# The five SiLU operations of an A head, dealt to five steps instead of one

## What was changed

The block of SiLU operations at (4, 0), three of the convolved k, q and v and two that evict the gate from PSUM, is broken up: k at (3, 4), q at (3, 5), the first part of the gate at (3, 6), v at (3, 7), the second part of the gate at (4, 0). The waits go along with the operations that need them. In program order each stands behind the step's eviction of the inversion. The operations, shapes and counts stay.

```diff
+    SILU = {(3, 4): ('k', 0), (3, 5): ('q', 0), (3, 6): ('g', 0), (3, 7): ('v', 0), (4, 0): ('g', 1)}
...
-                if h <= 7 and s == 4 and u == 0:
-                    if h >= 1:
-                        e.wait_ge(sem('f2_ps'), FPOS[('tv', h - 1, 1)] + 1)
-                    if h >= 3:
-                        e.wait_ge(sem('f2_fr'), FPOS[('ea', h - 3, 1)] + 1)
-                    for i in range(3):
+
+                if h <= 7 and (s, u) in SILU:
+                    kind, p = SILU[(s, u)]
+                    if kind == 'g':
+                        g = ('g', h, p)
+                        if p == 0 and h >= 3:
+                            e.wait_ge(sem('f2_fr'), FPOS[('ea', h - 3, 1)] + 1)
+                        evac_wait(g)
+                        e.activation(GR[h % 3][:, opart(p)], PS[FBANK[g]][:, 0:HLEN[p]], AF.Silu).then_inc(sem(FBANK[g] + '_fr'), 1)
+                    else:
+                        i = 'kqv'.index(kind)
+                        if i == 2 and h >= 1:
+                            e.wait_ge(sem('f2_ps'), FPOS[('tv', h - 1, 1)] + 1)
                         dst = Y3[i] if i < 2 else VSB
                         c0 = NE if i == 1 else 0
                         e.activation(dst[:, c0:NT], Y3[i][:, c0:NT], AF.Silu)._wait_ge(sem('conv'), 3 * h + i + 1).then_inc(sem('slu'), 1)
-                    for p in range(2):
-                        g = ('g', h, p)
-                        evac_wait(g)
-                        e.activation(GR[h % 3][:, opart(p)], PS[FBANK[g]][:, 0:HLEN[p]], AF.Silu).then_inc(sem(FBANK[g] + '_fr'), 1)
```

## What the kernel has to compute

```python
def mixer(h, grid, init_states, w_in, conv_w, ...):
    proj = h @ w_in
    aqkv, ag, aa, ab, bq, bk, bv, bo, bi, bf = jnp.split(proj, split_idx, axis=-1)
    aqkv = conv_centred(aqkv, conv_w)                     # 3 taps; grid rows apart for latents
    aq, ak, av = jnp.split(jax.nn.silu(aqkv).astype(f32), 3, axis=-1)      # SiLU of q, k, v
    aq = l2norm(aq.reshape(bn, t, H_A, DK_A))
    ak = l2norm(ak.reshape(bn, t, H_A, DK_A))
    ...
    oa_f, sa_f = gated_delta_chunked(aq, ak, av, g[:, :, 0], beta[:, :, 0], s0[:, 0])
    oa_b, sa_b = gated_delta_chunked(flip(aq), ...)
    ya = rmsnorm(oa_f + flip(oa_b), norm_a) * jax.nn.silu(ag.reshape(...)) # SiLU of the gate
```

## Baseline

| | |
|---|---|
| median of 3 runs | 2447.83 us (2447.31 to 2506.47) |
| profiled execution | 2440.88 us, its span 2439.3 us |
| spans of the 8 cores | 2426.9 to 2439.3 us |
| busy: PE / VectorE / ScalarE / GpSimd | 80% / 47% / 36% / 16% |
| chain that ended last, by engine | PE 63%, DVE 13%, issue 9%, DMA 7%, ACT 6% |
| eviction L1016 `cqp<-ps_i` | x320, 176.5 us busy, 319.7 us idle before it, 311.7 of them until PE's L949 |
| inversion matmul L945 `ps_i<-cqp` | x512, 140.4 us busy, 80.4 us idle before it, 78.7 of them until ScalarE's L1016 |

### Profiler output for the unedited kernel

How to read it: one execution, slowest core, us unless ns; L and a number is a source line. 1 busy time by engine, 2 the same in 40 slices (tenths; PEclk the granted TensorE clock), 3 DMA queues, 4 the chain that set the end, 5 groups by cost and what they waited for, 6 DMA issues and landing times.

```text
span 2439.3 us, 39995 instructions; the slowest of 8 cores (2426.9 to 2439.3 us)
## 1 busy us (share of the span) xinstructions
PE 1943.7 (80%) x12660; PEld 1220.6 (50%) x12660; DVE 1135.2 (47%) x3089; ACT 874.5 (36%) x2078; POOL 387.8 (16%) x632
## 2 busy tenths in 40 slices
PE   2246787787878787878988996596799999999993
PEld 0133565655555555655654442144366666566562
DVE  2415557565656565565657778725421111221106
ACT  1124646465555655564634334224311000111000
POOL 0112222222222322222210000011011110111000
PEclk8567768595958677676978986598899999999997
DMA  8983453535354444444454422199467666656552
GB/s 232 154 134 54 65 74 56 91 54 82 56 85 57 73 74 65 71 68 74 70 90 69 65 49 42 32 201 171 70 115 127 106 102 104 101 100 103 98 101 104
DMA packets 109527, 222.10 MB, mean 91 GB/s; under 512 B 9584, under 2 KB 62064, under 8 KB 109328
## 3 DMA queue, kind: packets, MB, share of 16 engines
q0 software_dynamic: 46224, 167.99, 42.9%
q1 hardware_dynamic: 63104, 51.55, 10.1%
HBM read 372.61 MB, written 14.86 MB: 159 GB/s over the span
## 4 chain that ended last, share of the span: by engine, by line
PE 63%; DVE 13%; issue 9%; DMA 7%; ACT 6%; DVEq 1%; POOL 0%; another core or an unknown queue 0%; ACTq 0%; SPq 0%; POOLq 0%
PE ps_f L1600 18%; PE ps_s L1600 12%; PE ps_f L801 11%; PE ps_i L945 5%; DMA wb<-w_ada 3%; PE ps_j L957 3%; PE ps_i L949 3%; DMA x<-xT 2%; DMA wb<-w_out 2%; PE ps_s L907 1%; PE ps_s L906 1%; ACT cqp L1016 1%; DVE oo L1287 1%; PE ps_s L908 1%; PE ps_s L894 1%
## 5 line engine op out<-in xcount | busy, mean ns | idle before, releaser
L801 PE MATMUL ps_f<-hT,wb 128*128 128x512 bf16 (+1 forms) x2240 | 464.2, 351 | 1.4 <-DMA wb<-w_in 1.3
L1016 ACT ACTIVATE cqp<-ps_i 128x512 fp32r<-128x512 f32 (+1 forms) x320 | 176.5, 551 | 319.7 <-PE ps_i L949 311.7
L1600 PE MATMUL ps_f<-yT,wb 128*128 128x256 bf16 (+1 forms) x1536 | 263.0, 330 | 18.7 <-ACT yT L1650 11.5
L801 PEld LDWEIGHTS ps_f<-hT,wb 128*128 128x128 bf16 x2240 | 206.6, 101 | 134.3 <-issue 26.0
L1600 PEld LDWEIGHTS ps_f<-yT,wb 128*128 128x128 bf16 x1536 | 151.0, 99 | 126.1 <-issue 32.8
L1600 PE MATMUL ps_f<-rtb,wb 128*128 128x512 bf16 (+1 forms) x1248 | 209.9, 327 | 0.0
L945 PE MATMUL ps_i<-cqp 128*128 128x128 f32 x512 | 140.4, 365 | 80.4 <-ACT cqp L1016 78.7
L1718 DVE TENSOR_TENSOR rtb<-rl 128x512 bf16<-128x512 f32 (+1 forms) x128 | 66.4, 556 | 274.4 <-ACT rl L1676 274.4
L1600 PE MATMUL ps_s<-yT,wb 128*128 128x512 bf16 (+1 forms) x1024 | 177.9, 332 | 9.9 <-DMA wb<-w_out 9.9
L1353 DVE TENSOR_TENSOR chr<-chr,ps_j 128x256 fp32r<-128x256 f32 x192 | 80.3, 418 | 226.4 <-PE ps_j L957 224.9
L1558 POOL DMA_DIRECT2D wb<-w x136 | 71.7, 528 | 625.8 <-PE ps_f L1600 372.9
(11 more groups left out here) (300 smaller groups left out, 3334.7 us busy)
## 6 DMA issues: line engine op xcount, KB each, us to landing
wb<-w POOLq DMA_DIRECT2D x136, 512.0 KB, 5.2
wb<-w_ada POOLq DMA_DIRECT2D x96, 512.0 KB, 9.2
wb<-w_in POOLq DMA_DIRECT2D x56, 512.0 KB, 7.6
bc<-scr_fm SPq DMA_DIRECT2D x128, 128.0 KB, 8.1
wb<-w_out POOLq DMA_DIRECT2D x32, 512.0 KB, 12.6
x<-xT SPq DMA_DIRECT2D x4, 2560.0 KB, 40.5
st_Cn<-stgb SPq DMA_DIRECT2D x32, 128.5 KB, 2.6
st_delta<-stg SPq DMA_DIRECT2D x64, 64.0 KB, 4.8
```

The costliest lines, as they stand in the source:

```text
L801: ins = e.matmul(PS[bank][:, 0:w], wb(i)[:, kc, :], hT[:, kc, c0:c1], start=kc == 0, stop=kc == 15)
L1016: e.activation(CQP[k % 2][:, 0:w].rearrange("p a d n -> p (a d n)").bitcast(F32R), PS['i'][:, 0:256 * w], AF.Copy)._wait_ge(sem('i_mm'), 6 ...
L1600: ins = e.matmul(PS[BK[j]][:, 0:HLEN[p]], wb(i)[:, kc, :], rhs, start=first and kc == 0, stop=last and kc == 15)
```

## Forecast, written ahead of the run

The inversion was taken as bound by latency, PE waiting for ScalarE's evictions in program order. 2447.8 us less 23 (gap) and 5 (clock) gave 2420 us, with 2399 to 2432 us in 8 of 10 cases.

## On the chip

Faster: a run takes 1.0% less time than it did.

| | before | after |
|---|---|---|
| median | 2447.57 us | 2420.02 us (2419.39 to 2420.9) |
| ratio to before | 1 | 0.9895, 95% interval 0.9882 to 0.9907 |
| spans of the 8 cores | 2426.9 to 2439.3 us | 2407.9 to 2417.8 us |
| busy: PE / VectorE / ScalarE | 1943.7 / 1135.2 / 874.5 us | 1943.8 / 1148.0 / 874.8 us |

The kernel is 1.05% faster by the ratio, between 23 and 29 us; the forecast was 2420 us. A few executions fell in a slower state of their chip (here 2506.47 us, one of the four before), and the medians from here on leave them out. They are 2447.3 against 2420.0 us, 27 us, and 2442.6 against 2416.5 us on the chip of the experiments. PE and ScalarE do the same work in the same busy time. VectorE's busy time on the slowest core grew by 13 us without an instruction more, which the forecast did not have in its sum.

The account below looks back on a forecast made before the run.

Parts of the forecast that it names:

- ScalarE's idle time takes the SiLUs nearly for free: Steps (3, 4) to (4, 0): 7.0 us of ScalarE idle time would take a table load and four SiLUs, about 5 us.
- The size of the gap: PE's idle time behind the SiLU block at (4, 0): 4.09 less 0.78, 3.3 us, in seven heads, 23 us saved.
- GpSimd's squares: Earlier squares on GpSimd would slow VectorE's chain; named only within the slower case, with no term in the sum.
- The clock: Light steps behind the gap: PE's clock falls anyway, some microseconds later, saving perhaps 0.5 to 1 us a head, 5 us in all.
- The table loads: Two table loads of a head stay, as steps (3, 4) to (4, 0) hold no Exp; load back still delays second eviction.
- the way to the other side: Delayed vbt and `uu`, and earlier GpSimd squares, cost 4 us a head more than is saved; then about 2453 us.

## Looking back

### Why the prediction was right

**The main cause.** In slot 4 of each head's eight slots, ScalarE evicts the inversion's products at each of the steps (4, 0) to (4, 4), from PSUM to `cqp`; first, second and third eviction below are those of (4, 0), (4, 1) and (4, 2). ScalarE works in program order, and the five SiLUs with their table load, 5.1 us from 541.97 to 547.07 in the trace before, stood between the first and the second eviction of a chain in which the tensor engine can't go on without the eviction. With the SiLUs moved to steps where ScalarE was idle anyway, the second eviction starts 1.41 us after the first instead of 5.72 us, in each of the seven heads that run beside an inversion. The steps from the third eviction on keep their length (10.25 us to the next slot; 66.3 us for the four slots behind, before and after). Seven times 4.31 us, less 0.63 us given back at the step between the second and the third, is 25.8 us; the kernel gained 1.05%, 27 us by the medians (2447.3 to 2420.0). It is not that the next head's data are ready earlier: with the whole block one step earlier than before, at (3, 7), its squares came earlier still than with the change, and the kernel was 13 us slower than the change.

**That ScalarE's idle time takes the SiLUs nearly for free: right.** The forecast put a table load and four SiLUs, 5 us, into 7.0 us of idle time of the steps (3, 4) to (4, 0). The idle time before the eviction to `uu`, at (3, 6), went from 4.11 to 0.59 us in one head, and the stretch around it, from the last `cqp` eviction of slot 3 to the first of slot 4, takes 8.53 us before and after. The scaling to `vbt` slid by 2.8 us, as said (2.6), and ended 0.9 us before the matmul that reads it. With the whole block put at (3, 7), where it does not fit, the eviction of (4, 0) came 2.3 us later than with the change, and 13.4 of the 26.1 us by which the change beats the kernel before on that chip were lost. With v and the gate left at (4, 0), 2.1 us of work, the second eviction came 1.0 us later, and 3.1 us of the kernel's time were lost, which is within the noise of the two medians. So what counts is neither the number of pieces nor their total, but how far each piece exceeds the idle time at its place.

**The size of the gap: mis-sized.** I took 4.09 - 0.78 = 3.3 us, subtracting the idle time of the matmul one step earlier. That was the wrong baseline. In (4, 0) PE has other work behind the inversion's matmuls (the products of k and q, and the recurrence), and with the second eviction early its next inversion matmul starts with no idle time at all; the whole 4.09 us were removable, and by the starts of the evictions it was 4.31 us. The term was 23 us and measured 30.

**GpSimd's squares: named as a risk, missing in the sum.** The forecast named the earlier squares of k as part of the way to a slower kernel and put nothing for them into the sum. The SiLUs that they need are now done long before, so they start 3.5 to 4.3 us earlier relative to the first eviction, and in five to seven heads of seven they fall on VectorE's addition of the masks. That addition then mostly takes 3.04 us instead of 0.68 us, ScalarE, whose Exps read the sum, waits 0.8 us for it, and the third eviction is late. Averaged over all heads this gave back 0.63 us a head, 4.4 us. With the squares held until the addition was done, the addition took 0.69 us again and the step its old 3.10 us in every head, and the kernel took 2414.5 us beside 2416.5 us for the change, a difference inside the two intervals; from the first to the last eviction the trace has 4.3 us less. In every head the squares stand behind a weight load that GpSimd issues once PE has finished a group of matmuls. In the two heads of core 7 where the addition was not hit, the squares started 0.57 us behind the first eviction instead of 0.13 to 0.24 us ahead of it. In one of them, that group of 16 matmuls ran at the lower clock and took 3.08 us, against 1.91 us in a head that was hit.

**The clock: right that it falls later, wrong that this gives time back.** I gave 5 us to a clock that stays up longer. In the head shown it fell 3.7 us behind the first eviction before, ahead of the matmuls released by the second, and 5.5 us behind it after, so the step from the second to the third eviction now runs at the full clock. It is no shorter for that: 3.10 us at a granted clock of 0.50 before (547.07 to 550.17) and 3.10 us at 1.00 after (535.59 to 538.69), since in this step the next eviction comes behind ScalarE's table load and four Exps. Of the steps behind, none moved by more than 0.1 us. Core 7, before and then after (us, busy time and instructions of PE, weight loads, VectorE, ScalarE and GpSimd, granted clock, DMA share, GB/s):

```profile
547.00:550.20 3.20, 1.94 (x22) 1.89 (x22) 0.77 (x3) 3.17 (x8) 0.73 (x1) 0.50 0.58 115
```

```profile
535.60:538.70 3.10, 2.16 (x32) 1.73 (x31) 1.65 (x6) 3.07 (x7) 1.48 (x1) 1.00 0.39 22
```

Over 54 us of light steps behind that, the granted clock was 0.50 before and 0.51 after (0.5 is the level of 1.2 GHz, of 2.4). Below are two stretches that start 4.6 and 4.4 us behind the first eviction, before and then after (us, PE's and the weight loads' busy time in one line's instructions, granted clock, DMA share, GB/s).

```profile
546.00:600.00 54.00, 3.73 (x96) 3.54 (x96) 0.50 0.53 82
```

```profile
538.60:592.60 54.00, 3.72 (x96) 3.53 (x96) 0.51 0.60 93
```

**The table loads: right that they stay.** Both remain in each head, at 1.28 us. The one back to Exp stands between the second and the third eviction as it did before. With 0.6 us of eviction, 1.28 us of load and four Exps of 0.4 us, which overlap a little, ScalarE is busy for 3.07 of the 3.10 us between the two evictions in the rows above. The Trainium skill, "ScalarE: Activation LUTs", section "What ACT_TABLE_LOAD costs", has about 1283 ns for the load, and the traces agree; it adds a drain of about 1380 ns to every switch. No such drain shows here: in the trace before, the eviction before the SiLUs ended at 541.96, the load started at 541.97 and the first SiLU at 543.26.

**The price of the way to the other side: its sum does not come out.** A kernel slower by 4 us a head more than is saved would take 2447.8 + 28 = 2476 us. The 2453 us that the forecast gave fit 4 us a head of delay in all, with the 23 us of the gap taken off (2447.8 - 23 + 28). Measured were 0.63 us a head from the squares and nothing from `vbt` and `uu`.

So the place and the direction were right, and the sum of 28 us met the measured 27 us partly by luck, by errors against each other: 7 us too little for the gap, 5 us too much for the clock, 4 us not counted for the squares. Put right they give 26 us.

### What to carry to other kernels

Where one engine evicts for a chain that alternates with another engine, look at each interval between two evictions and put side work where the timeline shows the engine idle, in pieces no longer than that idle time; the cost of a piece is what exceeds it. Size a gap by the distance between the starts of the chain's own instructions, before and in a stretch without the gap, not by subtracting an idle time of another step. Ask which operation on another engine becomes ready earlier by the move, and what it will then run beside: here two thirds of a microsecond a head were given back that way, and one more wait removed the overlap.

### What the runs showed of the hardware

VectorE's addition with both operands in SBUF (L1374, 512 fp32 columns) took 3.04 us beside GpSimd's multiplication (2.33 us) and 0.68 us otherwise; the difference, 2.36 us, is as long as GpSimd's whole operation. GpSimd was not slowed: 2.33 us beside it, 2.31 to 2.33 us apart from it. An addition of VectorE with one operand in PSUM (L1357) took its usual 0.42 us in the middle of the same GpSimd operation. The Trainium skill, "SBUF — State Buffer", section "Who interferes with whom", says that a VectorE instruction with two SBUF inputs contends with a GpSimd instruction that reads SBUF, and that the shared port pair is an exclusive lock; the traces of the change and of the kernel with held squares agree (3.04 and 0.69 us). The same section of the Trainium skill says that the issue order decides who blocks. By the recorded starts it was the first of the two that blocked: 405.07 us for the addition against 405.21 us for the squares, and in the first head of the same core, where the addition took 3.33 us, 276.04 against 276.48 us. The recorded start of a VectorE operation that comes right behind another of its engine (here the one at 404.73, which ended at 405.15) may be earlier than its first read; whether that is the reason is not shown.

The same step, bound by ScalarE, took 3.10 us with TensorE's granted clock at 0.50 and at 1.00: in a step that waits for ScalarE, the full clock gave nothing back here.
